# A decoder layer on eight cores: x read from DRAM already transposed, projection weights packed by partition

## The diff under test

The host lays x (prompt and decode tokens) out as `xt`, with a partition for each feature modulo 128, and each block of wD and wN as a tensor of its own with one contiguous run per partition. The kernel loads `xt` straight to xT in four chunks of 512 tokens and one of 64. The turning matmuls, their ScalarE copies, and the staging buffers are gone. The loads of x and wD are all issued ahead of step 0. The bytes and the casts to bf16 stay as they were; the residual path still reads x in its first layout.

```diff
+def _packed(w):
+    return np.ascontiguousarray(w.reshape(-1, 128, w.shape[1]).transpose(1, 0, 2))
...
+    ("xt", [128, 8, NT]),
+    ("wD0", [128, 8, 512]), ("wD1", [128, 8, 256]), ("wD2", [128, 8, 512]), ("wD3", [128, 8, 256]),
+    ("wN0", [128, 8, 512]), ("wN1", [128, 8, 512]), ("wN2", [128, 8, 512]), ...
...
-            x, c0, ws, xn = cols_d4(i), 0, 0, 4 * (i // 4) + 3
+            x, ws, xn = cols_d4(i), 0, i // 4
...
-        if i <= NB - 4:
-            turn_piece(4 + i, i)
...
+            def load_x(c):
+                t0, t1 = 512 * c, min(512 * c + 512, NT)
+                pool.dma_start(out=xT[:, :, t0:t1], in_=I["xt"][:, :, t0:t1]).then_inc(d_xt[c], 16)
+
+            def load_w(name, q):
+                pool.dma_start(out=W_OF[name][q][:, :, :], in_=I["w%s%d" % (name, q)][:, :, :]).then_inc(W_SEM[name][q], 16)
...
             load_x(0)
-            load_w(wD, "wD", 0, 512, d_wD[0])
-            for tb in range(1, 4):
-                load_x(tb)
-            load_w(wD, "wD", 512, 256, d_wD[1])
+            load_w("D", 0)
+            load_w("D", 1)
+            pool.dma_start(out=maskr[:, :, :], in_=I["maskr"][:, :, :]).then_inc(d_mk, 16)
+            for c in range(1, 4):
+                load_x(c)
+            load_w("D", 2)
+            load_w("D", 3)
+            load_x(4)
...
             for s in range(NSTEP):
-                if s <= 8:
-                    load_x(8 + s)
-                if s == 1:
-                    load_w(wD, "wD", 768, 512, d_wD[2])
-                if s == 2:
-                    load_w(wD, "wD", 1280, 256, d_wD[3])
                 if s in (5, 8, 11):
-                    q = (s - 5) // 3
-                    load_w(wN, "wN", 512 * q, 512, d_wN[q])
+                    load_w("N", (s - 5) // 3)
...
-                    pe.wait_ge(a_v, n_v[x_piece[pc["xneed"]] + 1])
+                    pe.wait_ge(d_xt[pc["xneed"]], 16)
...
-                for c in range(8):
-                    ins = pe.transpose(bank_bf(pc["i"] % 2)[:, c * 128:c * 128 + n], xst[tb % 4][0:n, 0, c * 128:(c + 1) * 128], idb[0:n, 0:n])
-                ins.then_inc(p_pj, 1)
...
-                act.copy(out=xT[:, 0:8, tb * 128:tb * 128 + n], in_=bank_bf(pc["i"] % 2).rearrange("p (a b) -> p a b", b=128)[:, :, 0:n]).then_inc(a_v, 1)
...
+                 xt=_packed(np.concatenate([xp[c], xs[n0:n1].reshape(NTS, D)], axis=0).T))
```

More of the change, by code:

```diff
@@ L97, in _prep_weights @@
     wg = w_in[:, 3072:5120]
-    return dict(wN=np.ascontiguousarray(wN), wD=np.ascontiguousarray(wD), wg=np.ascontiguousarray(wg),
+    return dict(wD0=_packed(wD[:, 0:512]), wD1=_packed(wD[:, 512:768]), wD2=_packed(wD[:, 768:1280]), wD3=_packed(wD[:, 1280:1536]),
+                wN0=_packed(wN[:, 0:512]), wN1=_packed(wN[:, 512:1024]), wN2=_packed(wN[:, 1024:1536]), wg=np.ascontiguousarray(wg),
                 wbra=np.ascontiguousarray(w_br_a[hperm, :]),
@@ L108 @@
     ("stc", [NS * 2, DFF]),
-    ("wN", [D, 1536]), ("wD", [D, 1536]), ("wg", [D, 2048]), ("wbra", [512, D]), ("wbrb", [256, D]),
+    ("xt", [128, 8, NT]),
+    ("wD0", [128, 8, 512]), ("wD1", [128, 8, 256]), ("wD2", [128, 8, 512]), ("wD3", [128, 8, 256]),
+    ("wN0", [128, 8, 512]), ("wN1", [128, 8, 512]), ("wN2", [128, 8, 512]), ("wg", [D, 2048]), ("wbra", [512, D]), ("wbrb", [256, D]),
     ("wo", [D, D]), ("wup", [D, 2 * DFF]), ("wdn", [DFF, D]),
@@ L176, in proj_attn @@
     xT = A.alloc([8, NT], BF16)
-    wD = A.alloc([8, 1536], BF16)
+    wD = [A.alloc([8, n], BF16) for n in (512, 256, 512, 256)]
     QKD = A.alloc([4, ND, 128], BF16)
@@ L180, in proj_attn @@
     end_d = A.off
-    wN = A.alloc([8, 1536], BF16)
+    wN = [A.alloc([8, 512], BF16) for _ in range(3)]
     ropeD = [A.alloc([4, 192], F32) for _ in range(3)]
@@ L184, in proj_attn @@
     VN = A.alloc([4, 390], BF16)
-    off_n = A.off
     QKN = A.alloc([9, 4, 128], BF16)
[L187 to L190, removed]
     R = [A.alloc([1, 512], F32) for _ in range(2)]
@@ L241, in proj_attn, with piece @@
     pieces = []
-    def piece(step, x, ntok, W, c0, n, wsem, xneed, rope_n=0, kinds=(0, 1), ti=0, dst=None, v=None, kout=None, vout=(), ring=None):
-        pieces.append(dict(step=step, x=x, ntok=ntok, W=W, c0=c0, n=n, wsem=wsem, xneed=xneed, rope_n=rope_n, kinds=kinds, ti=ti,
+    def piece(step, x, ntok, n, wsem, xneed, rope_n=0, kinds=(0, 1), ti=0, dst=None, v=None, kout=None, vout=(), ring=None):
+        pieces.append(dict(step=step, x=x, ntok=ntok, n=n, wsem=wsem, xneed=xneed, rope_n=rope_n, kinds=kinds, ti=ti,
                            dst=dst, v=v, kout=kout, vout=vout, ring=ring))
@@ L251, in out_slot @@
         return len(slots_out) - 1
[L253 to L257, removed]
     for i in range(32):
         if i < 16:
-            x, c0, ws, xn = cols_d4(i), 0, 0, 4 * (i // 4) + 3
+            x, ws, xn = cols_d4(i), 0, i // 4
             ku = out_slot(O["cb2_p"].rearrange("(p r) c -> r p c", r=4)[i % 4], 128, i) if i >= 12 else None
         else:
-            x, c0, ws, xn = cols_d16(i - 16), 768, 2, 15
+            x, ws, xn = cols_d16(i - 16), 2, 3
             ku = out_slot(O["cb3_p"].rearrange("(p r) c -> r p c", r=16)[i - 16], 128, i)
-        piece(i, x, 128, wD, c0, 512, ("D", ws), xn, 512, (0, 1), i, QKD[:, 0:4, i % ND, :], kout=(ku, 256, 0) if ku is not None else None, ring=("D", i))
-        piece(i, x, 128, wD, c0 + 512, 256, ("D", ws + 1), xn, v=(VD[:, i % ND, :], 0, 4), vout=[(ku, 0, 256, 256)] if ku is not None else [], ring=("D", i))
-        if i <= NB - 4:
-            turn_piece(4 + i, i)
+        piece(i, x, 128, 512, ("D", ws), xn, 512, (0, 1), i, QKD[:, 0:4, i % ND, :], kout=(ku, 256, 0) if ku is not None else None, ring=("D", i))
+        piece(i, x, 128, 256, ("D", ws + 1), xn, v=(VD[:, i % ND, :], 0, 4), vout=[(ku, 0, 256, 256)] if ku is not None else [], ring=("D", i))
     for h, nm in enumerate(("cb2_s", "cb3_s")):
@@ L271, in proj_attn @@
         ku = out_slot(O[nm], NTS, st_)
-        piece(st_, cols_s, NTS, wD, 768 * h, 512, ("D", 2 * h), 16, 512, (0, 1), -1, QS[:, 9 + 4 * h:13 + 4 * h, :], kout=(ku, 256, 0))
-        piece(st_, cols_s, NTS, wD, 768 * h + 512, 256, ("D", 2 * h + 1), 16, v=(VS[0:NTS, 0, 384 + 256 * h:640 + 256 * h], 0, 0), vout=[(ku, 0, 256, 256)])
+        piece(st_, cols_s, NTS, 512, ("D", 2 * h), 4, 512, (0, 1), -1, QS[:, 9 + 4 * h:13 + 4 * h, :], kout=(ku, 256, 0))
+        piece(st_, cols_s, NTS, 256, ("D", 2 * h + 1), 4, v=(VS[0:NTS, 0, 384 + 256 * h:640 + 256 * h], 0, 0), vout=[(ku, 0, 256, 256)])
     for j in range(-1, NB):
         s0 = STEP_S1 if j < 0 else STEP_N + 3 * j
-        x, ntok, ti, xn = (cols_s, NTS, -1, 16) if j < 0 else (cols_n(j), 128, 32 + j, j)
+        x, ntok, ti, xn = (cols_s, NTS, -1, 4) if j < 0 else (cols_n(j), 128, 32 + j, j // 4)
         rg = None if j < 0 else ("N", j)
@@ L285, in proj_attn @@
         vd = VS[0:NTS, 0, 0:384] if j < 0 else VN[:, j % 4, :]
-        piece(s0, x, ntok, wN, 0, 512, ("N", 0), xn, 512, (0,), ti, dst(0, 4), ring=rg)
-        piece(s0 + 1, x, ntok, wN, 512, 512, ("N", 1), xn, 512, (0, 1), ti, dst(4, 8), kout=kb_, ring=rg)
-        piece(s0 + 2, x, ntok, wN, 1024, 512, ("N", 2), xn, 128, (1,), ti, dst(8, 9), v=(vd, 128, 0 if j < 0 else 6), kout=ka_, vout=vout, ring=rg)
+        piece(s0, x, ntok, 512, ("N", 0), xn, 512, (0,), ti, dst(0, 4), ring=rg)
+        piece(s0 + 1, x, ntok, 512, ("N", 1), xn, 512, (0, 1), ti, dst(4, 8), kout=kb_, ring=rg)
+        piece(s0 + 2, x, ntok, 512, ("N", 2), xn, 128, (1,), ti, dst(8, 9), v=(vd, 128, 0 if j < 0 else 6), kout=ka_, vout=vout, ring=rg)
     for p_, pc in enumerate(pieces):
         pc["i"] = p_
-    at_step = [[pc for pc in pieces if pc["step"] == s and "tb" not in pc] for s in range(NSTEP)]
-    turns = {s: [pc for pc in pieces if pc["step"] == s and "tb" in pc] for s in range(-1, NSTEP)}
-    x_piece = {pc["tb"]: pc["i"] for pc in pieces if "tb" in pc}
+    at_step = [[pc for pc in pieces if pc["step"] == s] for s in range(NSTEP)]
     roped = [pc for pc in pieces if pc["rope_n"]]
@@ L367, in proj_attn @@
     d_o = [K.sem("d_o%d_p" % q) for q in range(6)]
-    d_xs = [K.sem("d_xs%d_p" % q) for q in range(4)]
+    d_xt = [K.sem("d_xt%d_p" % q) for q in range(5)]
     d_wD = [K.sem("d_wD%d_p" % q) for q in range(4)]
@@ L380, in proj_attn @@
     W_SEM = {"D": d_wD, "N": d_wN}
+    W_OF = {"D": wD, "N": wN}
     n_out_pieces = lambda pc: pc["kout"] is not None
@@ L502, in prepare @@
                 if x == 0:
-                    pool.wait_ge(p_pj, max(pc["i"] for pc in pieces if pc.get("W") is wD) + 1)
+                    pool.wait_ge(p_pj, max(pc["i"] for pc in pieces if pc["wsem"][0] == "D") + 1)
                     pool.wait_ge(p_pv, 32)
@@ L536, in _ @@
             load_x(0)
-            load_w(wD, "wD", 0, 512, d_wD[0])
-            for tb in range(1, 4):
-                load_x(tb)
-            load_w(wD, "wD", 512, 256, d_wD[1])
+            load_w("D", 0)
[6 more added lines that the diff above has]
+            load_x(4)
```

(21 more changed lines are left out.)

## The computation

```python
def _project(x, w_in):
    n, t, _ = x.shape
    qa, ka, va, qb, kb, vb, ga, gb = jnp.split(x @ w_in, SPLIT_POINTS, axis=-1)
    heads = lambda z: z.reshape(n, t, -1, HEAD_DIM)
    return heads(qa), heads(ka), heads(va), heads(qb), heads(kb), heads(vb), ga, gb

def _prompt_mixer(x, w_in, sink_a, w_br_a, w_br_b, w_o):
    ...
    qa, ka, qb, kb = _rope(qa, pos), _rope(ka, pos), _rope(qb, pos), _rope(kb, pos)
    s = _band_scores(qa.reshape(n, t, A_KV_HEADS, A_GROUP, HEAD_DIM), ka, A_WINDOW)
    ...
    for g, (win, dil) in enumerate(B_DIL):        # ((128, 1), (512, 4), (2048, 16))
        qg, kg, vg = (_stride_split(z[:, :, hs], dil) for z in (qb, kb, vb))
        s = _band_scores(qg[:, :, :, None], kg, win // dil)
        p, lse = _softmax_lse(s)
    ...
    return _merge(oa, ob, ga, gb, w_br_a, w_br_b, w_o), kv_a, kv_b
```

## Where the time went without the edit

| | before |
|---|---|
| time, median of 3 | 1362.78 us (1361.65 to 1366.42) |
| span of the profiled execution, slowest core | 1360.4 us |
| spans of the 8 cores | 1336.0 to 1360.4 us |
| TensorE matmul busy | 1123.0 us, 83% |
| VectorE busy | 678.3 us, 50% |
| ScalarE busy | 585.6 us, 43% |
| GpSimd busy | 468.7 us, 34% |
| moved by the DMA engines | 133.44 MB |

### One profiled run, no edit

How to read it: one execution, slowest core, us unless ns; L and a number is a source line. 1 busy time by engine, 2 the same in 40 slices (tenths; PEclk the granted TensorE clock), 3 DMA queues, 4 the chain that set the end, 5 groups by cost and what they waited for, 6 DMA issues and landing times. The chain is left out here.

```text
span 1360.4 us, 25012 instructions; the slowest of 8 cores (1336.0 to 1360.4 us)
## 1 busy us (share of the span) xinstructions
PE 1123.0 (83%) x7416; PEld 569.1 (42%) x7416; DVE 678.3 (50%) x1377; ACT 585.6 (43%) x1178; POOL 468.7 (34%) x730
## 2 busy tenths in 40 slices
PE   3879995887885925969696974699999999999996
PEld 1546652443443412434343443344444444444443
DVE  0436553767773321342425253266666666536555
ACT  1457542656665421252524244355555555421111
POOL 2424453877652311281745535222322111000000
PEclk9989997999996967979798896799999999999998
DMA  9995759999733899280825401665665433223331
GB/s 152 149 137 143 161 142 145 117 114 121 97 66 93 169 139 189 39 179 7 159 40 113 85 25 47 71 73 63 77 80 63 48 33 32 78 69 129 107 111 63
DMA packets 190997, 133.44 MB, mean 98 GB/s; under 512 B 108774, under 2 KB 169426, under 8 KB 190802
## 3 DMA queue, kind: packets, MB, share of 16 engines
q0 software_dynamic: 111632, 64.70, 35.9%
q1 hardware_dynamic: 79234, 67.14, 21.2%
HBM read 147.39 MB, written 34.40 MB: 134 GB/s over the span
## 5 line engine op out<-in xcount | busy, mean ns | idle before, releaser
L1575 PE MATMUL psum<-arena 128*128 128x512 bf16 (+1 forms) x1760 | 316.1, 343 | 0.0
L632 PE MATMUL psum<-arena 128*128 128x512 bf16 (+3 forms) x952 | 213.5, 362 | 6.5 <-ACT arena L730 5.2
L1575 PEld LDWEIGHTS psum<-arena 128*128 128x128 bf16 x1760 | 148.5, 98 | 167.5 <-issue 2.4
L1592 PE MATMUL psum<-arena 128*128 128x512 bf16 (+1 forms) x748 | 162.0, 379 | 4.3 <-DVE arena L1672 3.3
L1684 DVE SCALAR_TENSOR_TENSOR arena<-arena 128x512 f32<-128x512 f32 x88 | 66.1, 752 | 127.1 <-ACT arena L1647 116.1
L632 PEld LDWEIGHTS psum<-arena 128*128 128x128 bf16 (+1 forms) x952 | 95.9, 118 | 77.3 <-issue 29.4
L1392 DVE TENSOR_TENSOR arena<-psum,arena 128x512 f32<-128x512 f32 (+1 forms) x80 | 44.3, 593 | 165.4 <-PE psum L1300 112.7
L724 ACT ACTIVATE arena<-psum,arena 128x256 bf16<-128x256 f32 (+1 forms) x320 | 116.6, 458 | 13.8 <-DVE arena L851 13.8
L851 DVE TENSOR_REDUCE arena<-psum 128x2 f32<-128x512 f32 (+1 forms) x160 | 90.3, 606 | 56.0 <-PE psum L682 53.6
L1592 PEld LDWEIGHTS psum<-arena 128*128 128x128 bf16 (+1 forms) x748 | 73.5, 99 | 91.9 <-issue 5.1
L1294 PE MATMUL psum<-arena 128*128 128x512 bf16 (+1 forms) x320 | 71.4, 372 | 40.9 <-PEq L935 33.0
(11 more groups left out here) (195 smaller groups left out, 1579.2 us busy)
## 6 DMA issues: line engine op xcount, KB each, us to landing
arena<-wup POOLq DMA_DIRECT2D x44, 256.0 KB, 5.3
arena<-cb POOLq DMA_DIRECT2D x40, 256.0 KB, 8.2
arena<-xp SPq DMA_DIRECT2D x16, 512.0 KB, 7.3
h_scr<-arena POOLq DMA_DIRECT2D x16, 512.0 KB, 3.5
arena<-h_scr SPq DMA_DIRECT2D x16, 512.0 KB, 5.2
y_p<-arena SPq DMA_DIRECT2D x16, 512.0 KB, 3.5
cb_k<-cb POOLq DMA_DIRECT2D x24, 256.0 KB, 5.9
arena<-cb_k SPq DMA_DIRECT2D x24, 256.0 KB, 4.3
```

Of the source, the lines that this page charges most:

```text
L632: ins = pe.matmul(bank(pc["i"] % 2, pc["n"], 0, 0, pc["ntok"]), pc["x"](kc), pc["W"][:, kc, pc["c0"]:pc["c0"] + pc["n"]], start=(kc == 0), ...
L1575: ins = pe.matmul(bank(2 * (c % 4) + part, TT_), wu[j % 3][:, kc, part * 128:(part + 1) * 128], hTv[:, kc, t0:t0 + TT_], start=(kc == 0), ...
L1592: ins = pe.matmul(bank(b0 + hf, 512, 0, 0, n), gT[:, j, s0:s0 + n], Wd[:, j, hf * 512:(hf + 1) * 512], start=(j == 0), stop=(j == NJ - 1))
```

## Measured

Change in run time: +1.5%.

The changed kernel took 1387.75 us (1363.43 us before, measured beside it); the ratio is 1.0152, interval [1.0111, 1.0193], so it is slower by about 21 us. The other three took 1377.31 to 1389.06 us. The profiled execution is the fastest of them, with a span of 1375.8 us on its slowest core, core 2 (before: core 7).

The account below looks back on a forecast made before the run. The first stage was taken as held by PE's turning, ScalarE copies and full DMA engines, later stages by PE's steps. 1362.8 - 11 (stage) - 1 (start) + 1.5 (other DMA waits) made about 1352 us, range 1341 to 1363.

Parts of the forecast that it names:

- Removing the turning of x is worth about 11 us: First stage, projection of the dilated heads: dropping turning matmuls and the ScalarE copies holding up projections gains about 11 us.
- upper bound of 23 us: First stage: thirteen steps took 77.2 us; at the 4.17 us pitch without turns they would be 54 us.
- The bytes read stay what they were: Loads of x and weights: bytes read unchanged, only queued at once instead of at the turning's pace; no size given.
- Half of the bound: First stage: about 11 us of 23 us taken as gain, since shorter steps hide less of the q and k transposes.
- some 1 to 2 us: Later stages: some 1 to 2 us may be lost in other DMA waits; entered in the sum as 1.5 us.
- The rival that was named: First stage: queued loads delay DMA transposes, scores wait 1.5 us more in each of 16 steps: 1375 us; slower had 0.09.
- Later stages shift along with the first: Stages after the first: paced by PE's steps, so they move along with the first stage's gain.

## Looking back

### Why the prediction was wrong

The forecast was 1352 us, 1341 to 1363; the kernel took 1387.75 us. The main cause of the slowdown is the length of the runs in which the packed weights land: 8 KB per partition and block (4 KB for the narrow ones) in place of 1 KB (512 B). With the weights put back side by side in one tile, so that they land in short runs, and all else of the change kept, the kernel took 1350.61 us, 0.9922 of the time before against 1.0152 with long runs: 2.3 points, some 31 us. The loss also needs the loads queued ahead of step 0: with the long runs kept and the loads paced by the steps it took 1361.37 us, 0.9987.

- **Removing the turning of x is worth about 11 us.** The size came out: with short runs the change gains 0.78% of 1363 us, 10.6 us, and thirteen steps took 64.7 us in place of 77.2. The steps without turns run at about 4.2 us once nothing blocks them. But the 11 us were half of an upper bound of 23 us, with about 12 us kept back for later transposes; with short runs the scores waited only 10.2 - 5.8 = 4.4 us more, so that the half came out is in part luck. With x transposed and loaded straight in runs of 1 KB, that kernel also shows that x's layout does not undo the gain.

- **"The bytes read stay what they were", and packing the weights has no term of its own.** This is the step that failed. The prediction counted bytes and took the packing at nothing. It changed the packets: 1.0 KB each before, 6.7 KB after (1.18 MB in 176 packets between 80 and 100 us). The DMA transposes of rotated q and k go through the same 16 engines, on SyncE's queue, whose packets of about 250 bytes (0.25 MB in 1027) took 272 ns each beside the long ones; before, that queue's packets took 40 ns. The scores, which need the transposes, waited 35.7 us in the median core, 5.8 us before.

- **Half of the bound, and "some 1 to 2 us" for other DMA waits.** These were the terms for such waits, and the first was mis-sized: some 12 us were kept back, and the added wait is 35.7 - 5.8 = 30 us, more than the whole bound. No row gave the half; the one wait for a transpose that the prediction shows, 5.60 us, stood in a kernel in which the loads' packets held 1.0 KB.

- **The rival that was named, each transpose made later by the queued loads (1375 us; any slowdown had a chance of 0.09), is what happened, though it left the run length out.** It foresaw 1.5 us more in each of 16 steps, 24 us; the median core waited 30 us more, and on the slowest core the waits were five, of up to 14.1 us. Queueing the loads ahead does not bring the loss by itself: with short runs and the same queue the kernel is faster than before. Long runs do some harm without it: put alone into the kernel before, they took 1371.23 us, ratio 1.0050 [1.0018, 1.0083]. Together they cost most: pacing, with the long runs kept, took the ratio from 1.0152 to 0.9987, and the transposes still held the scores once for 23.42 us, while 472 load packets of 6.1 KB passed. What pacing would bring with short runs was not run.

- **Run length grades it.** Each block cut in two runs (4 and 2 KB) took 1370.01 us, between 1350.61 and 1387.75 us, and a packet of SyncE's queue took 155 ns, between 63 and 272 ns, in the same stretch and with the same issue of loads. With the loads paced it took 122 ns beside packets of 6.1 KB, so length is not all that sets it. Nor is it one block: long runs in the undilated weights alone took 1372.8 us, with an 18.93 us wait up to 84 us; long runs in the dilated weights alone waited 11.45 us up to 64 us (its two comparable times, 1362.56 and 1371.01 us, give no ratio).

- **The clock fell with the waits; the prediction has no term for it.** In the changed kernel the granted clock was 0.59 between 60 and 100 us, where it had been 0.90 and 0.93. Matmul groups there took 1.90 us at the 1.2 GHz level that take 1.07 us at 2.4 GHz. With short runs it was 1.00 and 0.91. How much of the 31 us is clock and how much wait was not separated; the waits of the scores differ by 35.7 - 10.2 = 25.5 us between the two kernels.

- **Later stages shift along with the first.** This held in the main. In the median core the first matmul of the mixing stage begins 18 us later (533.9 against 515.6 us) and the last stage ends 16 us later; little is won back behind.

The Trainium skill, "DMA: Bandwidth & Descriptors", section "Queues, rings and completion order", says that each engine goes round its queues at packet granularity, draining a whole packet of one before it turns to the next. The trace fits that as far as it goes: packets of SyncE's queue take 272 ns each beside load packets of 6.7 KB and 40 ns beside 1.0 KB. No run here shows the turn-taking itself, or that its packet is the one counted in the profile, so why a longer run delays its neighbours so much stays an inference.

### What to carry to other kernels

Before packing a load into long contiguous runs, look for small transfers that run beside it and that an engine waits for, DMA transposes above all: here, with the loads queued ahead, the same bytes in 8 KB runs in place of 1 KB turned a gain of 10.6 us into a loss of about 21 us. Packing in DRAM and packing on chip are separate choices: with the blocks side by side in one tile the packets stayed short, and that kernel was the fastest of those run here. Count packets and their size on each queue, not only bytes, in the stretch where the scores or matmuls wait.

### What was not expected of the hardware

With larger packets the rate was lower in one kernel and not in another: the engines moved 72 GB/s between 80 and 100 us with long runs queued ahead (load packets of 6.7 KB) and 145 GB/s in the same stretch with short ones, at a DMA share of 1.20 and 1.24. With the long runs paced, between 60 and 80 us, they moved 157 GB/s (3.14 MB in 20 us, load packets of 6.1 KB) at a share of 1.20. So packet size alone does not lower the rate, and what does stays open. A backlog of all of x and half of the weights in short packets left the transposes at a median of 10.6 us from issue to landing on the slowest core between 30 and 110 us, against 8.4 us before and 29.1 us with long runs.
